# Regrouped steps of the delta rule and the attention heads among the expert gathers, and head 0 chosen alone in the opening

**Trace summary.** How to read it: one execution, slowest core, us unless ns; L and a number is a source line. 1 busy time by engine, 2 the same in 40 slices (tenths; PEclk the granted TensorE clock), 3 DMA queues, 4 the chain that set the end, 5 groups by cost and what they waited for, 6 DMA issues and landing times. The chain is left out here.

```text
span 1871.6 us, 16275 instructions
## 1 busy us (share of the span) xinstructions
PE 1446.3 (77%) x4942; PEld 803.9 (43%) x4942; DVE 1342.4 (72%) x2936; ACT 525.0 (28%) x1424; POOL 649.9 (35%) x516
## 2 busy tenths in 40 slices
PE   8978846987977897697868798768779678676654
PEld 7766534544534453443333353444335344322211
DVE  2544368788886877686677786677678688888777
ACT  3211013332322221251251321142135133232321
POOL 0000032444453423343343333334325334544452
PEclk9999868999998898798987899979889788888977
DMA  5340298999999999999999999999999999999995
GB/s 200 121 160 21 74 390 367 365 387 420 394 411 421 388 425 423 423 401 423 426 408 422 375 422 426 422 405 402 424 424 395 418 375 421 420 409 419 414 423 246
DMA packets 86950, 688.16 MB, mean 368 GB/s; under 512 B 9664, under 2 KB 9920, under 8 KB 12624
## 3 DMA queue, kind: packets, MB, share of 16 engines
q0 software_dynamic: 73728, 536.90, 70.0%
q1 hardware_dynamic: 13136, 150.21, 19.4%
HBM read 686.03 MB, written 1.05 MB: 367 GB/s over the span
## 5 line engine op out<-in xcount | busy, mean ns | idle before, releaser
L718 POOL DMA_INDIRECT ring<-peer_uv,idx x512 | 649.7, 1269 | 1193.1 <-PE banks L1025 494.6
L1618 DVE CUSTOM_DVE_ANT_0 ring<-ring,x_rows 128x1024 f32<-128x1024 f32 x512 | 614.1, 1222 | 266.5 <-DMA ring<-peer_uv,idx 262.5
L1025 PE MATMUL banks<-ring,diag 128*128 128x512 f32 x1236 | 653.4, 677 | 184.9 <-ACT diag L1219 182.4
L1025 PEld LDWEIGHTS banks<-ring,diag 128*128 128x128 f32 x1236 | 253.5, 216 | 528.7 <-issue 268.8
L910 PE MATMUL banks<-wbuf,xT 128*128 128x512 f32 x576 | 284.4, 651 | 66.8 <-DMA wbuf<-shared_w_kv 34.3
L1631 DVE SCALAR_TENSOR_TENSOR acc<-ring,wts,acc 128x1024 f32<-128x1024 f32 x199 | 255.1, 1282 | 10.8 <-ACT wts L1208 3.1
L1203 ACT ACTIVATE gel<-dots 128x2 f32<-128x2 f32 x256 | 51.7, 202 | 658.8 <-DVE dots L1618 658.4
L910 PEld LDWEIGHTS banks<-wbuf,xT 128*128 128x128 f32 x576 | 118.2, 210 | 218.5 <-issue 142.9
L741 PE MATMUL banks<-xT,wbuf 128*128 128x128 f32 (+1 forms) x1344 | 198.6, 310 | 6.7 <-DMA wbuf<-peer_w_query 5.3
L741 PEld LDWEIGHTS banks<-xT,wbuf 128*128 128x128 f32 x1344 | 186.2, 195 | 26.8 <-issue 10.5
L1051 ACT ACTIVATE arena<-banks 128x512 f32<-128x512 f32 (+2 forms) x128 | 74.7, 598 | 290.8 <-PE banks L910 185.9
(11 more groups left out here) (145 smaller groups left out, 969.1 us busy)
## 6 DMA issues: line engine op xcount, KB each, us to landing
wbuf<-shared_w_kv SPq DMA_DIRECT2D x24, 2048.0 KB, 12.2
wbuf<-peer_w_query SPq DMA_DIRECT2D x15, 2048.0 KB, 13.6
wbuf<-attn_w_q SPq DMA_DIRECT2D x12, 2048.0 KB, 11.8
wbuf<-dn_w_in SPq DMA_DIRECT2D x8, 2048.0 KB, 8.3
ring<-peer_uv,idx POOLq DMA_INDIRECT x512, 11.7
wbuf<-attn_w_out SPq DMA_DIRECT2D x4, 2048.0 KB, 12.1
ring<-dn_w_out SPq DMA_DIRECT2D x2, 2048.0 KB, 14.9
sub_keys_t<-peer_sub_keys SPq DMA_DIRECT2D x16, 256.0 KB, 7.7
```

Of the source, the lines that this page charges most:

```text
L718: eng.indirect_dma_start(row(q), None, uv_tab[g // 2], bass.IndirectOffsetOnAxis(ap=idx[:, at:at + 1], axis=0))\
L1025: ins = eng.matmul(banks[:, c * SLICE:(c + 1) * SLICE], lhsT=diag[:, at:at + P], rhs=row(q)[:, D + c * SLICE:D + (c + 1) * SLICE], start=f ...
L1618: eng.tensor_tensor_reduce(up, up, xtile(g % 2), 1.0, 0.0, ALU.mult, ALU.add, dots[:, k:k + 1]).then_inc(dotted, 1)
```

**Starting point.**

| what | value |
|---|---|
| median of three runs | 1875.01 us (1873.75 to 1876.62) |
| profiled execution: its own time, and its span | 1873.4 us, 1871.6 us |
| busy: PE, DVE, ACT, POOL | 77%, 72%, 28%, 35% of the span |
| mean granted TensorE clock | 0.886 |
| gathers | 512, 536.90 MB, 70.0% of the DMA engines' span |
| all bytes read | 686.03 MB, 367 GB/s over the span |
| first gather issued; first dot of a gathered row | 242.61 us; 252.62 us |

**Computes.**

```python
x = layer_norm(ALPHA * x + mixer(x))      # delta rule in layer 0, attention in layer 1
def block(xb):                            # 128 tokens of the expert mixer
    qh = (xb @ w_query).reshape(t_blk, 8, 2, 128)
    sc = einsum('thcd,hckd->thck', qh, sub_keys)          # 128 scores for each head and half
    top_s, top_i = top_k(sc, 16)
    cand_s = top_s[:, :, 0, :, None] + top_s[:, :, 1, None, :]
    best_s, pos = top_k(cand_s.reshape(..., 256), 16)
    idx = take_along_axis(cand_i, pos)                    # 16 experts for each head and token
    gate = softmax(best_s)
    act = gelu(einsum('thkd,td->thk', take(u_tab, idx), xb))
    return einsum('thk,thkd->td', gate * act, take(v_tab, idx))
x = layer_norm(ALPHA * x + block(x))
```

**Patch.** The places of the delta rule of tile 1 are a new list, in which products and the VectorE step that reads them share a place; the softmax step of a head joins its scores, and its output joins its weighting. The mix, its norm and the next scores get single places, and a query product and its score product are placed apart. In a place with VectorE steps that pair's adds follow the steps, in the same place; otherwise they stay behind the next pair's dots. In the opening, query and score products are made for head 0 alone first, then for head 1. `experts` comes ahead of the part of `gates` that waits for the exponential, which is now `shares`. The table of costs follows.

```diff
+VECTOR_STEPS = ("keys", "scaled", "grams", "started", "masked", "doubled", "values", "carried", "summed", "gate_out",
+                "normed", "mix_summed", "mix_scaled", "mix_shifted", "measured", "scaled_rows", "shifted", "top", "best", "gates", "experts", "shares", "rotated",
+                "soft", "out")
...
+def second_tile_steps():
+    def both(*kinds):
+        return [(kind, 1, f) for kind in kinds for f in range(2)]
+    out = [both("keys", "after_keys"), [("scaled", 1, 0)], [("scaled", 1, 1)], both("betas"),
+           both("grams", "after_grams") + [("started", 1, 0)], [("flipped", 1, 0)]]
+    for s in range(1, LEVELS):
+        out += [[("masked", 1, s), ("after_masked", 1, s)], [("doubled", 1, s), ("after_doubled", 1, s)]]
+        out += [[("flipped", 1, s)]] if s < LEVELS - 1 else []
+        if s == 4:
+            out[-1] += [("values", 1, 0), ("after_values", 1, 0)]
+    out += [[("carried", 1, 0), ("after_carried", 1, 0)], both("targets"), both("summed", "after_summed"),
+            both("gate_out"), both("gated")]
+    return out
...
 def opening_steps():
...
-    return out + [("scores", 0, 0), ("z", 1, 0), ("z", 3, 0)] + choice_steps(0, (0, 0)) + choice_steps(0, (0, 1))
+    out += [("scores", 0, (0, 0)), ("scores", 0, (0, 1)), ("z", 1, 0)]
+    return out + choice_steps(0, (0, 0)) + [("z", 3, 0)] + choice_steps(0, (0, 1))
...
 def choice_steps(g, n):
-    return [(kind, g, n) for kind in ("top", "best", "gates", "experts")]
+    return [(kind, g, n) for kind in ("top", "best", "gates", "experts", "shares")]
...
 def attend_steps(t):
...
-        for h in range(HALF + 2):
+        for h in range(HALF + 1):
...
-            put(0.7, head("pturn", h - 1) + head("score", h) + head("out", h - 2))
-            put(0.7 if h <= HALF else 0.0, head("weigh", h - 1) + head("soft", h))
-        put(0.3, [("heads", t, f)])
+            put(0.8, head("pturn", h - 1) + head("score", h) + head("soft", h))
+            put(0.8 if h else 0.0, head("weigh", h - 1) + head("out", h - 1))
+        put(0.8, [("heads", t, f)])
...
 def gather_steps(g):
...
-        chain([("scores", g, n)], SCORES_AT[n - 1], SCORES_AT[n - 1])
+        put(SCORES_AT[n - 1], [("query", g, n), ("sc", g, n)])
...
-            places += inverse_steps(1, {}) + output_steps(1)
+            places = second_tile_steps()
...
-        chain([(float(kind == "normed"), (kind, min(g, 1), (g + 1) % 2)) for kind in ("begun", "normed", "mixed")],
-              *MIXED_AT)
-        chain([("scores", g + 1, 0)] + choice_steps(g + 1, 0), *NEXT_AT)
+        put(MIXED_AT, [(kind, min(g, 1), (g + 1) % 2) for kind in
+                       ("begun", "finished", "spread", "mix_summed", "mix_scaled", "mix_shifted", "mixed")])
+        put(NEXT_SCORES, [("query", g + 1, 0), ("sc", g + 1, 0)])
+        chain(choice_steps(g + 1, 0), *NEXT_AT)
...
-SCORES_AT = (0.3, 2.0, 8.0)
+SCORES_AT = ((0, 2), (4, 5), (15, 16))
-DELTA_AT = (2.6, 24.3)
-ATTEND_AT = (2.6, 25.0)
-MIXED_AT = (25.1, 26.6)
-NEXT_AT = (28.0, 30.4)
+DELTA_AT = (2.6, 23.8)
+ATTEND_AT = (2.6, 24.1)
+MIXED_AT = (48, 49, 50, 51, 52, 53, 54)
+NEXT_SCORES = (55, 56)
+NEXT_AT = (28.6, 30.1)
...
-    "targets": (1.0, 0.0), "summed": (1.0, 0.0), "after_summed": (0.0, 1.5), "gated": (0.6, 2.5),
-    "begun": (14.0, 0.0), "finished": (7.0, 0.0), "normed": (3.8, 10.0), "mixed": (2.2, 0.0),
+    "targets": (1.0, 0.0), "summed": (1.0, 0.0), "after_summed": (0.0, 1.5), "gate_out": (0.0, 2.7), "gated": (0.6, 0.0),
+    "begun": (7.0, 0.0), "finished": (7.0, 0.0), "normed": (3.8, 10.0),
+    "spread": (3.8, 0.0), "mix_summed": (0.0, 3.2), "mix_scaled": (0.0, 2.9), "mix_shifted": (0.0, 2.7),
+    "mixed": (2.2, 0.0),
...
+                if q == 2:
+                    eng.wait_ge(*ps.full("query", 0, (0, 1)))
...
             def gates(g, n):
...
                 did(eng.tensor_copy(posf[:, 0:2 * k], posc[:, 0:2 * k]))
+                did.wait()
+            def shares(g, n):
...
                 eng.wait_ge(gx_out, HEADS * g + first + count)
                 did(eng.tensor_reduce(gden[:, hs], gt, AX_X, ALU.add))
...
+            def works(steps):
+                return any(kind.removeprefix("after_") in VECTOR_STEPS and kind not in SPLIT for kind, _, _ in steps)
             for g in range(4):
-                for i, steps in enumerate(gather_steps(g)):
+                places = gather_steps(g)
+                for i, steps in enumerate(places):
                     dot_rows(g, i)
-                    if i:
-                        if i == 1 and g:
-                            summed_rows(g - 1)
+                    if i == 1 and g:
+                        summed_rows(g - 1)
+                    if i and not works(places[i - 1]):
                         add_rows(g, i - 1)
-                    elif g:
+                    elif i == 0 and g:
                         add_rows(g - 1, BATCHES - 1)
                         with_residual(g - 1)
                     for st in steps:
                         step(*st)
+                    if works(steps):
+                        add_rows(g, i)
```

More of the change, by code:

```diff
@@ L87, in output_steps @@
     both = [[(kind, t, f) for f in range(2)] for kind in ("targets", "summed", "after_summed")]
-    return out + both + [[("gated", t, 0)], [("gated", t, 1)]]
+    return out + both + [[("gate_out", t, 0), ("gated", t, 0)], [("gate_out", t, 1), ("gated", t, 1)]]
 def flat(places):
@@ L109, in opening_steps @@
     end = flat(output_steps(0))
-    out += end[:-1] + [("begun", 0, 0)] + end[-1:] + [("finished", 0, 0), ("normed", 0, 0)]
+    out += end[:-2] + [("begun", 0, 0)] + end[-2:] + [("finished", 0, 0), ("normed", 0, 0)]
     out += [("mixed", 0, 0)]
-    return out + [("scores", 0, 0), ("z", 1, 0), ("z", 3, 0)] + choice_steps(0, (0, 0)) + choice_steps(0, (0, 1))
+    out += [("scores", 0, (0, 0)), ("scores", 0, (0, 1)), ("z", 1, 0)]
+    return out + choice_steps(0, (0, 0)) + [("z", 3, 0)] + choice_steps(0, (0, 1))
 def choice_steps(g, n):
-    return [(kind, g, n) for kind in ("top", "best", "gates", "experts")]
+    return [(kind, g, n) for kind in ("top", "best", "gates", "experts", "shares")]
 def attend_steps(t):
@@ L166, in chain, with put @@
             placed.append((at, st))
+    def put(pairs, steps):
+        for pair, st in zip(pairs, steps):
+            placed.append((pair / 2, st))
     for n in range(1, 4):
-        chain([("scores", g, n)], SCORES_AT[n - 1], SCORES_AT[n - 1])
+        put(SCORES_AT[n - 1], [("query", g, n), ("sc", g, n)])
     for n in range(1, 4):
@@ L174, in gather_steps @@
         if g == 0:
-            places = [[("keys", 1, 0), ("keys", 1, 1)], [("after_keys", 1, 0), ("after_keys", 1, 1)],
-                      [("scaled", 1, 0), ("betas", 1, 0)], [("scaled", 1, 1), ("betas", 1, 1), ("grams", 1, 0)],
-                      [("after_grams", 1, 0), ("grams", 1, 1)], [("after_grams", 1, 1)]]
-            places += inverse_steps(1, {}) + output_steps(1)
+            places = second_tile_steps()
             chain([(float(i == 0), st) for steps in places for i, st in enumerate(steps)], *DELTA_AT)
@@ L256, in fills @@
     if kind == "scores":
-        return [(("query", a, b), 4 + b % 2, 1), (("sc", a, b), 2 + b % 2, 1)]
+        turn = b[1] if isinstance(b, tuple) else b % 2
+        return [(("query", a, b), 4 + turn, 1), (("sc", a, b), 2 + turn, 1)]
+    if kind == "query":
+        return [((kind, a, b), 4 + b % 2, 1)]
+    if kind == "sc":
+        return [((kind, a, b), 2 + b % 2, 1)]
+    if kind == "spread":
+        return [(("gb", "mix", a, b, i), (2, 3, 6, 7)[i], 1) for i in range(4)]
     if kind == "x2":
@@ L385, in step_weights @@
     if kind == "scores":
-        return [("query", a, b)]
+        return [] if b == (0, 1) else [("query", a, 0 if isinstance(b, tuple) else b)]
+    if kind == "query":
+        return [(kind, a, b)]
     if kind == "half_slice":
@@ L397, in last_reader, with scored, part_of @@
         return (key[0], 2 * key[1] + 1)
-    return key
+    if key == ("query", 0, 0):
+        return ("query", 0, (0, 1))
+    return key
+def scored(g, n):
+    return (0, (0, 1)) if (g, n) == (0, 0) else (g, n)
+def part_of(n):
+    return (n[0], slice(2 * n[1], 2 * n[1] + 2)) if isinstance(n, tuple) else (n, slice(0, 4))
 def norm_row(which, layer, i):
@@ L683, in load_sub_keys @@
                 if turn:
-                    eng.wait_ge(*ps.full("sc", *divmod(turn - 1, 4)))
+                    eng.wait_ge(*ps.full("sc", *scored(*divmod(turn - 1, 4))))
                 eng.dma_start(skb[:, :], sub_keys[g // 2][n]).then_inc(sk_land, 16)
@@ L691, in step_loads @@
                         small_loads()
-                if st[0] == "scores":
-                    load_sub_keys(st[1], st[2])
+                if st[0] in ("scores", "query") and st[2] != (0, 1):
+                    load_sub_keys(st[1], part_of(st[2])[0])
             for st in opening_steps():
@@ L887, in mixed, with query, sc_products @@
```

(77 more changed lines are left out.)

**Outcome.** The kernel needs nearly the same time, 0.28% less.

| what | before | after |
|---|---|---|
| median of 20 runs each | 1872.78 us (1865.8 to 1877.18) | 1867.34 us (1860.1 to 1874.11) |
| ratio | | 0.9972, 95% interval 0.9959 to 0.9985 |
| profiled execution, its span | 1871.6 us | 1868.0 us |
| busy: PE, DVE | 77%, 72% | 78%, 72% |
| first gather issued; first dot of a row | 242.61; 252.62 us | 230.73; 244.86 us |

The kernel is 5.4 us faster, 0.28%: the direction forecast, about a third of the size. (Twenty runs put the kernel before at 1872.78 us, 2.2 us under the 1875.0 of three runs that the forecast started from.) The timeline of the opening after the change answers to the earlier trace rows; columns are as there.

What follows compares the result with a forecast made beforehand. The prediction took the DMA engines as the bound once gathers run, plus the gathers' start and slower stretches. From 1875.0 us it took 11.5 for the start and 4 for group ends: 1859.5 us, range 1848 to 1873.

Steps and rivals of the forecast that it cites:

- What bounds the kernel: Once gathers run, DMA engines set the time, share 1.01 at 423 GB/s in 700 to 800 us; slower stretches add to it.
- The chain to the first gather: Opening, query products to head 0's indices: halved products (4.4, 0.5 us), no gates wait (8.48), small operations (0.6) save 14.0 us.
- The first dot: Opening: no dot starts before both heads are chosen; put near 243.5 us instead of 252.6, 9 us earlier.
- The term of the start: Opening: most of the earlier start of the gathers survives, 9 to 14 us, 11.5 us taken.
- the ring: Gather slots: eight rows, about 20 us of transfers, said to keep most of the early start.
- The sum: Whole kernel: 1875.0 - 11.5 - 4 = 1859.5 us; faster by over 0.2% given 0.86.
- The ends of the groups: Group ends: DMA rate dips losing 2.4 and 4.7 us; half of three such dips taken as gain, 4 us.
- The regrouped delta rule and heads: Delta rule and attention heads: regrouping moves work inside a bound that is elsewhere, so zero gain.
- The path to a slower kernel: Merged places: VectorE waits for TensorE, ring slots free late, 25 us given back in group 0, 1884 us; slower: 0.07.

**Why the prediction was wrong.**

**What bounds the kernel: right for most of it.** It was said that the DMA engines set the time once gathers run, and that the rest is the stretches below that rate. The rate in 700 to 800 us is 423 GB/s before and 424 after. But only the ends of the groups were counted as such stretches; the longest, 290 to 400 us, ran at 363 GB/s before and 355 after, 15.6 and 17.7 us of bytes lost. The Trainium skill, DMA: Bandwidth & Descriptors, section Specifications, gives a fabric ceiling of 435 GB/s for a core; the stretches here stay just below it.

**The chain to the first gather: right in its steps, 2 us too long in the changed kernel.** Half the query products and no wait for the gates were to start it 14.0 us earlier. It came 11.9 us earlier in the changed kernel, 13.8 us with the opening alone changed. Halving the first product, 8.72 us, was to save 4.4; the half took 6.76 us in the changed kernel and saved 2.0. Its start runs at the lower level of TensorE's clock, 1.2 GHz, behind 6.3 us of which TensorE was busy for 1.96: the granted clock is 0.50 in 212.3 to 215 us before and 0.98 in 215 to 217, and in the changed kernel still 0.50 to 217. With the opening alone changed the half took 5.45 us. The first dot was put near 243.5 us and came at 244.86.

**The term of the start: this is the step that failed, by its size.** 11.5 us were taken for it, with the reason that the ring holds about 20 us of transfers and so keeps most of an early start. With the opening alone changed the kernel took 1868.14 us against 1872.38, 4.2 us less (ratio 0.9981, 0.9967 to 0.9995). The sum took the DMA engines for idle ahead of the first gather. They were not: between 230 and 242 us they moved 329 GB/s, two query slices for the first places of group 0. Started earlier, the gathers share the engines with these loads, the dot of the fourth row starts 6.7 us later than without them, and GpSimd's wait for the first free slot grows from 6.71 to 16.64 us. What is gained is the holes in the old rate: by the bytes of 230 to 260 us 4.0 us with the opening alone changed, 2.2 us in the changed kernel's execution. This is the main cause of the miss, and it is the main cause of the 5.4 us measured too: the opening, with its 4.2 us, is the one part of the change that is shown to gain by itself. With the two loads cut to 8 KB, in both kernels, the same new opening is worth 13.9 us (1875.13 against 1861.25), and its first gather is 13.6 us early: the ring keeps the start, as was said, once nothing else wants the DMA engines. Some of the 13.9 may be a loss of rate that the cut kernel before has later, 380 against 404 GB/s in 400 to 500 us, up to 5.7 us. The Trainium skill, DMA: Bandwidth & Descriptors, section Issuing engines are not separate DMA queues, says that transfers started by SyncE and GpSimd run on the same 16 engines and interleave; the times to landing agree, 14.0 us for the two query slices beside gathers and 7.9 us ahead of them.

**The ends of the groups: the dips as forecast, the sum not.** 4 us were taken for smaller dips, called half of three; half of three dips of 2.4 to 4.7 us is nearer 5.3. In the changed kernel 600 to 640 us went from 381 to 408 GB/s, 1050 to 1090 from 365 to 397 and 1390 to 1440 from 398 to 406, 6.5 us at 423. But nothing was taken for what the move does to the steps ahead of the ends: with the ends alone changed the kernel took 1879.9 us against 1872.38 (ratio 1.0026, 1.0013 to 1.0039). Its rate fell by 24 GB/s in 800 to 900 us and by 27 in 1200 to 1300, at the attention heads. There the transposes of a head and the softmax that they read had come to share a place, and TensorE waited 8.0 and 8.8 us for it against 2.8 and 3.7 before. The adders of 61 rows changed as well, and their part is open.

**The regrouped delta rule and heads: taken as zero, and that was wrong too.** The bound was said to lie elsewhere. Put back alone in the changed kernel, the old lists cost 5.8 us (1873.14 against 1867.34; ratios to the kernel before 1.0011 and 0.9972, and the intervals do not meet). With them TensorE stood still for 16.15 and 17.59 us before the transposes of head 0, gathers behind it waited 10.67 and 11.95 us for a slot, and the rate was 396 GB/s in 700 to 800 us and 373 in 1200 to 1300, against 424 and 400: there the DMA engines are not the bound. As far as the traces show, the regrouping mends what the earlier ends had broken; whether it gains anything with the old ends was not measured, and 21 rows had another adder.

**The path to a slower kernel, VectorE waiting for products in its own place:** such waits came, 38.6 to 75.5 us over the span, and the kernel did not become slower for them. In one execution each, 290 to 600 us ran 4.9 us behind the kernel before in bytes, and 1.1 us ahead of it with the old lists put back. Kernels with the old lists lie from 8.6 us behind to 1.1 ahead there, so a cost of the regrouping in this stretch is not shown, and putting the lists back gained nothing in all.

**The sum that the runs give:** by the ratios -0.19% for the opening, +0.26% for the ends alone, -0.39% for the regrouping behind them, 0 for the order of the adds, together -0.32% against the measured -0.28%. By the medians it is -4.2 + 7.5 - 5.8 = -2.5 us against -5.4, so the account closes to about 3 us and is no proof that the parts add. Not isolated are the order of experts and shares inside the groups, the split of the scores there, and the new adders: the changed table of costs gives 95 of the 512 rows to the other engine than before.

**What to carry to other kernels.**

Where the DMA engines are the bound, count the bytes and not the start: read what they move in the stretch that an early start is to fill, and take as gain only the holes in it (here 4.0 us of a start 13.8 us earlier). A stretch that looks free because the large stream has not begun may be carrying the loads that the stream would otherwise have to make room for.
Filling a dip at the end of a stage takes room from its middle; read the rates of both. When a list of steps is pressed into fewer places, look for a product that has come into the same place as the step it reads, above all behind a long step of that engine: here that was a wait of up to 17.59 us.

**What the runs showed of the hardware that was not expected.**

Taking 4.2 MB of loads away, 9.9 us at 423 GB/s, gave no measurable time in the kernel before (ratio 1.0011, 0.9995 to 1.0028), where they run ahead of the gathers; with the earlier gathers beside them the same loads cost 6.9 us (1868.14 against 1861.25, measured at different times). The two loads of a query slice took a median of 7.9 us from issue to landing ahead of the gathers and 14.0 us beside them, and the first eight gathers 21.6 us beside these loads against 11.2 without.

Halving a product whose start ran at a granted clock of 0.50 took less than half of its time away: 8.72 us became 6.76 in one kernel and 5.45 in another.
